# Final norm of a two-layer decoder step, spread in stages over the last feed-forward steps, with its last product on GpSimd for three of five tiles

### What is the reference?

```python
def rms_norm(x, g):
    xf = x.astype(jnp.float32)
    y = xf * lax.rsqrt(jnp.mean(xf * xf, axis=-1, keepdims=True) + EPS)
    return (y * g.astype(jnp.float32)).astype(x.dtype)

def conv_ffn(h, w_up, conv_w, conv_b, w_down, prev):
    L = h.shape[1]
    up = h @ w_up
    ext = jnp.concatenate([prev.astype(up.dtype), up], axis=1)
    c = conv_b + conv_w[0] * ext[:, 0:L]
    for j in range(1, CONV_W):
        c = c + conv_w[j] * ext[:, j:j + L]
    a, b = jnp.split(c, 2, axis=-1)
    y = (jax.nn.silu(a) * b).astype(h.dtype)
    return y @ w_down, ext[:, L:]

# end of the trunk, after both layers
x = x + ff
y = rms_norm(x, p['norm_final'])
```

### What does the change do?

In the last group each norm is cut into parts. Squares move into the middle of a step (after its second chunk), TensorE's sum goes between up and down, and the inverse root stays at the step's end. For tiles 0 to 2 VectorE multiplies by the gain, after the step's additions to x, and GpSimd then multiplies by the inverse root, after its copies of that step. Tiles 3 and 4 keep the norm on VectorE.

```diff
@@ pool_ffn, end of each step
             if ti == 0 and g + 1 < NG:
                 pool_ffn_load(l, g + 1)
+            t = f_norm_last(l, si)
+            if t is not None and on_pool(t):
+                pool_ffn_last(t)
@@
+    def on_pool(ti):
+        return ti < NTF - 2
+
+    def y_written(ti):
+        return yn_ok.at(ti) if on_pool(ti) else h_ok.at("y", ti)
+
+    def pool_ffn_last(ti):
+        s0, n, smp = tl512[ti]
+        pool.wait_ge(gain_ok.at(ti))
+        pool.wait_ge(rcp_ok.at("y", ti))
+        for k in range(KD):
+            i = pool(G.tensor_tensor(x[:, k, s0:s0 + n], x[:, k, s0:s0 + n], f_rstd[:, :n], ALU.mult))
+        i.then_inc(*yn_ok.done(ti))
+
+    def dve_ffn_last_gain(ti):
+        s0, n, smp = tl512[ti]
+        dve.wait_ge(sq_ok.at("y", ti))
+        for k in range(KD):
+            i = dve(V.tensor_scalar(x[:, k, s0:s0 + n], x[:, k, s0:s0 + n], norms[:, 6, k:k + 1], None, ALU.mult))
+        i.then_inc(*gain_ok.done(ti))
+
+    def act_ffn_last_squares(ti):
+        s0, n, smp = tl512[ti]
+        act.wait_ge(xf_ok.at(1, (NG - 1) * NTF + ti, KD - 1))
+        norm_squares(("y", ti), ("y", ti - 1) if ti else None, n, f_sq, lambda k: x[:, k, s0:s0 + n])
+
+    def act_ffn_last_rstd(ti):
+        n = tl512[ti][1]
+        functions(LN_EXP)
+        if ti > 0:
+            act.wait_ge(y_written(ti - 1))
+        act.wait_ge(ss_ok.at("y", ti))
+        act(A.activation(f_rstd[:, :n], bank("ss", "y", ti)[:, :n], AF.Ln, bias=epsb[:, 0:1], scale=1.0 / D)).then_inc(*rms_ok.done("y", ti))
+        act.wait_ge(rms_ok.at("y", ti))
+        act(A.activation(f_rstd[:, :n], f_rstd[:, :n], AF.Exp, scale=-0.5)).then_inc(*rcp_ok.done("y", ti))
@@ pe_ffn
                 pe_ffn_up(l, si)
+            t = f_norm_last(l, si)
+            if t is not None and si != len(ffn_steps):
+                norm_pe(("y", t), tl512[t][1], f_sq, turn(0, 8))
             if 1 <= si <= len(ffn_steps):
                 pe_ffn_down(l, si - 1)
-            t = f_norm_last(l, si)
-            if t is not None:
+            if t is not None and si == len(ffn_steps):
                 norm_pe(("y", t), tl512[t][1], f_sq, turn(0, 8))
@@ act_ffn
             if t is not None:
-                s0, n, smp = tl512[t]
-                act.wait_ge(xf_ok.at(l, si - 2, KD - 1))
-                norm_act(("y", t), ("y", t - 1) if t else None, n, f_sq, f_rstd, lambda k: x[:, k, s0:s0 + n])
+                if si >= len(ffn_steps):
+                    act_ffn_last_squares(t)
+                act_ffn_last_rstd(t)
@@ act_ffn_up, after each chunk
+            t = f_norm_last(l, si)
+            if t is not None and (j, half) == (0, 1):
+                act_ffn_last_squares(t)
@@ dve_ffn
             t = f_norm_last(l, si)
-            if t is not None:
+            if t is not None and on_pool(t):
+                dve_ffn_last_gain(t)
+            if t is not None and not on_pool(t):
                 s0, n, smp = tl512[t]
                 norm_dve(("y", t), n, f_rstd, lambda k: x[:, k, s0:s0 + n], 6, lambda k: x[:, k, s0:s0 + n], [])
```

More of the change, by code:

```diff
@@ L355, in emit @@
     xf_ok = sg("ffn_x", dve)
+    yn_ok = sg("final_norm", pool)
+    gain_ok = sg("final_gain", dve)
     ffn_steps = [(g, ti) for g in range(NG) for ti in range(NTF)]
@@ L375, in sp_ffn @@
             for ti, (s0, n, smp) in enumerate(tl512):
-                sp.wait_ge(h_ok.at("y", ti))
+                sp.wait_ge(y_written(ti))
                 sp(Y.dma_start(out=O["yT"][:, :, s0:s0 + n].rearrange("k p t -> p k t"), in_=x[:, :, s0:s0 + n])).then_inc(*st_y.dma(ti))
```

### What does the profiler show before the change?

How to read it: one execution, slowest core, us unless ns; L and a number is a source line. 1 busy time by engine, 2 the same in 40 slices (tenths; PEclk the granted TensorE clock), 3 DMA queues, 4 the chain that set the end, 5 groups by cost and what they waited for, 6 DMA issues and landing times.

```text
span 3077.6 us, 39101 instructions; the slowest of 8 cores (3055.7 to 3077.6 us)
## 1 busy us (share of the span) xinstructions
PE 2189.2 (71%) x14699; PEld 1180.4 (38%) x14868; DVE 1865.9 (61%) x3274; ACT 1372.1 (45%) x2539; POOL 656.3 (21%) x1274
## 2 busy tenths in 40 slices
PE   4666420553679789999983766765468979999995
PEld 3454310231334334444442554543233534444442
DVE  3445459475433388898892444444423369888887
ACT  3555412224233375555541444343223366555555
POOL 1111436354011022212210001003301111222211
PEclk9777655666789899999996888886578989999997
DMA  9000230003486622112107000003587640222103
GB/s 186 1 1 1 62 86 0 4 1 52 69 131 89 107 42 42 19 24 42 22 11 110 1 1 1 1 1 104 157 133 114 93 90 1 42 42 42 21 1 123
DMA packets 143518, 159.00 MB, mean 52 GB/s; under 512 B 7760, under 2 KB 113888, under 8 KB 143328
## 3 DMA queue, kind: packets, MB, share of 16 engines
q0 software_dynamic: 100848, 113.83, 23.2%
q1 hardware_dynamic: 42480, 42.66, 4.5%
HBM read 229.68 MB, written 28.02 MB: 84 GB/s over the span
## 4 chain that ended last, share of the span: by engine, by line
PE 48%; DVE 23%; ACT 12%; issue 6%; DMA 5%; POOL 4%; POOLq 1%; SPq 0%; DVEq 0%; ACTq 0%
PE bank L437 11%; PE bank L1097 8%; PE bank L454 6%; DVE s_cc L533 4%; PE bank L789 4%; PE bank L1137 3%; PE bank L942 3%; PE bank L1425 3%; DVE s_cc L535 3%; DVE s_x L553 2%; PE bank L303 2%; DVE s_hall L311 1%; DMA s_wgu<-gla_wgu 1%; POOLq L215 1%; ACT s_f_sq L285 1%
## 5 line engine op out<-in xcount | busy, mean ns | idle before, releaser
L437 PE MATMUL bank<-s_hall,s_wup 128*128 128x512 bf16 (+1 forms) x3446 | 668.8, 351 | 69.8 <-DVE s_x L553 51.6
L437 PEld LDWEIGHTS bank<-s_hall,s_wup 128*128 128x128 bf16 x3520 | 306.4, 100 | 426.5 <-DVE s_x L553 59.4
L502 ACT COPY s_ext<-bank 128x512 f32<-128x512 f32 (+1 forms) x440 | 222.6, 506 | 317.7 <-PE bank L437 317.4
L454 PE MATMUL bank<-s_yb,s_wdn 128*128 128x512 bf16 (+1 forms) x1748 | 331.8, 345 | 28.1 <-ACT s_cc L505 23.5
L533 DVE SCALAR_TENSOR_TENSOR s_cc<-s_ext,s_cw,s_cc 128x512 f32<-128x512 f32 (+1 forms) x440 | 287.6, 654 | 78.5 <-ACT s_cc L505 71.3
L505 ACT ACTIVATE s_cc<-bank,s_cb,s_cw 128x512 f32<-128x512 f32 (+1 forms) x440 | 312.5, 712 | 0.0
L535 DVE SCALAR_TENSOR_TENSOR s_cc<-s_ext,s_cw,s_cc 128x512 f32<-128x512 f32 (+1 forms) x440 | 289.7, 658 | 15.6
L414 POOL COPY s_tail<-s_ext 128x2 f32<-128x2 f32 x352 | 119.1, 338 | 751.5 <-ACT s_ext L502 750.8
L553 DVE TENSOR_TENSOR s_x<-s_x,bank 128x512 f32<-128x512 f32 (+1 forms) x480 | 247.1, 590 | 0.0
L454 PEld LDWEIGHTS bank<-s_yb,s_wdn 128*128 128x128 bf16 x1760 | 150.0, 99 | 202.7 <-ACT s_cc L505 33.2
L1097 PE MATMUL bank<-s_a_h,s_w_in_c 128*128 128x256 bf16 (+2 forms) x1224 | 133.4, 271 | 72.4 <-DMA s_wgu<-gla_wgu 42.1
(11 more groups left out here) (355 smaller groups left out, 3539.8 us busy)
## 6 DMA issues: line engine op xcount, KB each, us to landing
s_wup<-ffn_up POOLq DMA_DIRECT2D x20, 1024.0 KB, 11.8
s_x_kt<-kTc POOLq DMA_DIRECT2D x32, 512.0 KB, 10.0
s_x_vt<-vc POOLq DMA_DIRECT2D x32, 512.0 KB, 8.3
s_wdn<-ffn_dn POOLq DMA_DIRECT2D x10, 1024.0 KB, 18.4
s_x<-xT SPq DMA_DIRECT2D x8, 1024.0 KB, 27.3
s_wkv<-wkv POOLq DMA_DIRECT2D x8, 1024.0 KB, 28.1
s_c_sS<-st_gla POOLq DMA_DIRECT2D x16, 512.0 KB, 5.2
gla_s<-s_c_sS SPq DMA_DIRECT2D x16, 512.0 KB, 3.4
```

What stands on the lines that cost most here:

```text
L437: i = pe(T.matmul(ps[:, :n], f_wup[r][:, k, half, 128 * j:128 * j + 128], f_hall[:, k, s0:s0 + n], start=(k == 0), stop=(k == KD - 1)))
L454: i = pe(T.matmul(ps[:, :n], f_wdn[r][:, j, 128 * oc:128 * oc + 128], f_yb[si % 2][:, j, :n], start=(j == 0), stop=(j == gs - 1)))
L502: act(A.copy(ev[:, :, 2:L + 2], pv)).then_inc(*ext_ok.done(l, si, j, half))
```

### How fast was the old version?

| what | before |
|---|---|
| time, median of 3 runs | 3072.47 us (3071.37 to 3075.57) |
| span of the profiled execution, slowest core | 3077.6 us |
| spans of the 8 cores | 3055.7 to 3077.6 us |
| TensorE busy, whole span | 2189.2 us (71%) |
| VectorE busy | 1865.9 us (61%) |
| ScalarE busy | 1372.1 us (45%) |
| GpSimd busy | 656.3 us (21%) |
| 3000 to 3050 us: TensorE / VectorE / ScalarE / GpSimd busy | 32.8 / 43.1 / 35.2 / 8.7 us |

### What happened to the run time?

Change in run time: +0.89%.

The changed kernel is slower: 3097.26 us median (3093.35 to 3101.52) against 3071.37 us (3069.07 to 3075.57), 25.9 us more; the ratio on record is 1.0089, 95% interval [1.0075, 1.0102].

The account below looks back on a forecast made before the run. VectorE was taken to set the pace in the last steps, with GpSimd's product in series. About 10 us for each of two steps and 5 us at the end sum to 25 us more: 3097 us, range 3087 to 3105.

Parts of the forecast that it names:

- gain plus product replace norm and its wait: Last two 512-token steps: gain then GpSimd product in series, about 13 us, replace 7.6; 5.5 us more in each.
- the squares in mid-step: Between second and third chunk: squares on ScalarE make VectorE wait about 4 us for the third chunk's first tap, each step.
- the two steps: Two 512-token steps near the end: series gain and product plus the wait for squares, about 10 us each, so 20.
- the end: Last stretch: tile 2's product must finish before tile 3's inverse root overwrites the one buffer; with mid-step work, 5 us more.
- way to the other side: Same steps: ScalarE and GpSimd run ahead or beside VectorE, saving 4 us in each of two, 3064 us; chance faster 0.06.

### Why was the prediction right, and where it was off?

**The main cause.** VectorE, which sets the pace of these steps, stands still while GpSimd multiplies. GpSimd's product of a tile (9.8 us) starts only when VectorE has applied the gain, and stands in GpSimd's order ahead of the short copies of carried columns that VectorE's next tap needs. That wait is 10.2 us in one step and 10.5 us in the next. From the first tap of the third tile in the last group to the end of the kernel, the change costs 25.8 us (102.1 against 76.2 us before). With only the next step's four copies moved ahead of each product, this fell to 86.0 us.

**Right: gain plus product replace norm and its wait.** The prediction put 13 us in the place of 7.6, 5.5 us more in each of the last two steps of 512 tokens. With the product put on GpSimd alone and the squares left where they were, these steps grew by 5.8 and 5.5 us. The terms: eight gain multiplications took 3.25 us (3 to 4.5 was said), the product 9.8 us (9 to 10). The wait that went away was 2.22 us in the first step, as said, and 2.86 us in the second.

The Trainium skill, "GPSIMD Engine Reference", section "4.1 Engine selection", says elementwise work with two inputs is about two times slower on GpSimd. The trace agrees: a 512-wide product takes 9.8/8 = 1.23 us there and 5.39/8 = 0.67 us on VectorE, which in that time also applies the gain. So the split takes 3.25 us of VectorE and 9.8 us of GpSimd for what one instruction a block did in 5.39 us.

**Right in both together, not alone: the squares in mid-step.** The prediction charged 4 us a step for ScalarE making 4.25 us of squares between the second and third chunk; VectorE's wait there is 3.75 us. Put on top of the product, the stages (squares and sum in mid-step) add 3.8 us to each of the two steps (29.44 against 25.64 us, 29.77 against 25.93). But the stages alone, with the norm on VectorE, cost only 1.5 and 0.9 us a step, since they also save its wait of 2.2 and 2.9 us for the inverse root. In the full change this saving is worth nothing: with the product alone, GpSimd started these products on the end of the gain, and the inverse root was there by then.

**Rounded up: the two steps.** The prediction's own terms, 5.5 and 4 us, make 9.5 us a step, which it took as 10 and so 20 us for both. The two steps measured 9.6 and 9.3, together 18.9 us.

**Off: the end, mis-sized.** The prediction counted 5 us for the last step, of 64 tokens, to the end of the norm: tile 2's product holds the one buffer of the inverse root, with gain and squares again in mid-step. This stretch grew by 6.9 us, by 0.7 with the product alone and by 2.4 with the stages alone. The product alone is nearly free there because the next tile's sum runs beside it and ends 2.1 us before it, where that sum had stood behind VectorE's norm. With the stages, VectorE waits 4.03 us for squares in mid-step and another 2.66 us for the down products, which TensorE makes behind the sum. So the last additions to x start 9.6 us into the step and not 2.8, and gain (3.25 us) and product (9.8 us) follow in series. The product of this tile taken back to VectorE gave 4.2 of the 6.9 us.

**Right: no way to the other side.** The way named was that GpSimd works beside VectorE, leaving only the gain, at 3064 us. That needs another order, and when the order was mended the kernel still took 3082.4 us: beside the product VectorE's taps went from 0.75 to 1.64 us and more. Contention accounts for about 4.6 of the 9.8 us that this kernel keeps above the one before; the rest comes with the squares in mid-step and the end. A kernel with the copies ahead of the product and the squares back at the step's end was not run, so whether the product on GpSimd can win in any order stays open.

**The total.** 25 us were predicted, 25.8 measured in the traces and 25.9 between the medians (3097.26 against 3071.37 us). That the sum is so close is in part luck: 1.1 us too much for the two steps stands against 1.9 us too little for the end.

### What carries over to other kernels?

Before work is moved to an idle engine, look at what stands behind it in that engine's order: a 0.17 us copy that the pacing engine needs was held up by 9.8 us of product. GpSimd was busy for 21% of the span, and yet it had no free time here, because its next short instruction was always waited for. Work handed to it by the pacing engine at the end of a step is in series unless the next step can start without it. Costs of two changes that each remove the same wait don't add up: product and stages alone cost 12.0 and 4.8 us, and together 25.8. Price them together, and measure them alone.

### What was not expected of the hardware?

VectorE taps of 64 elements beside a 512-wide GpSimd product took 1.18 to 1.30 us in place of 0.28, and taps of 512 elements 1.64 to 1.75 us in place of 0.75. So a tap lost 0.9 to 1.0 us at either length, a little less than one GpSimd instruction (1.23 us). GpSimd's eight instructions took 13.41 us beside the 512-wide taps and 9.82 us beside the 64-wide ones, as long as alone. The 64-wide additions to x, with one input in PSUM, met the product for some 0.9 us in the changed kernel and kept their time (eight in 1.13 us, as before).

TensorE's granted clock was 0.97 in the 10 us ahead of the product, 0.71 while TensorE was busy for 0.10 of 10 us, and 0.50 (1.2 GHz) in the next 10 us, where the sum over channels took 3.59 us for eight matmuls. What this costs was not measured by itself. In the steps of 512 tokens VectorE sets the pace. In the last step it waits 2.66 us for TensorE, behind a sum of 3.60 us, but the same sum took 3.59 us in the kernel before.
